# One softmax over three dilated groups, with the weighted sums accumulated in PSUM beside the next head's products

**Profiler page.** The page is one execution under the profiler, slowest core; times in us unless marked ns, Lnnn a source line. Parts: engine busy times, 40 slices in busy tenths (PEclk is TensorE's granted clock), DMA queues, the critical chain, the costliest instruction groups (busy, mean ns, idle before and its releaser), DMA issues.

```text
span 3455.1 us, 34443 instructions
## 1 busy us (share of the span) xinstructions
PE 2978.4 (86%) x13129; PEld 2348.8 (68%) x13129; DVE 1685.1 (49%) x3025; ACT 1234.0 (36%) x2218; POOL 1081.4 (31%) x736
## 2 busy tenths in 40 slices
PE   6899998997878878797976987887579899999998
PEld 5777776776666657576764754544457788888886
DVE  3544445346455554636464536889954422212224
ACT  2311114344444444443445434554232421212122
POOL 2332223433333342433333232333103332323231
PEclk7999999998989999898987998888899999999998
DMA  6232331312111111112112121000011111111111
GB/s 179 55 98 62 85 86 55 119 50 58 41 54 44 49 37 49 49 37 61 37 49 74 32 73 45 25 1 1 1 49 43 37 46 52 45 54 42 56 40 64
DMA packets 315006, 184.32 MB, mean 53 GB/s; under 512 B 9246, under 2 KB 310234, under 8 KB 314586
## 3 DMA queue, kind: packets, MB, share of 16 engines
q1 hardware_dynamic: 314842, 182.12, 18.4%
HBM read 169.50 MB, written 12.60 MB: 53 GB/s over the span
## 4 chain that ended last, share of the span: by engine, by line
PE 55%; DVE 24%; ACT 8%; issue 6%; DMA 4%; POOL 3%; SPq 0%; DVEq 0%; ACTq 0%; POOLq 0%
PE psum L1101 45%; DVE work_t L1636 3%; DVE top_t L1634 3%; PE psum L1181 1%; DMA w_raw_t<-in_conv_w_in 1%; DVE swp_t L1502 1%; DVE rot_t L1500 1%; ACT swp_t L1814 1%; ACT prob_t L1833 1%; PE psum L1205 1%; DVE qk_t L1507 1%; DVE prob_t L1533 1%; PE psum L1159 1%; ACT swp_t L1813 1%; POOL w_lo_t L2058 1%
## 5 line engine op out<-in xcount | busy, mean ns | idle before, releaser
L1101 PE MATMUL psum<-h_hi_t,w_hi_t 128*128 128x512 f32 x2576 | 1061.9, 412 | 82.4 <-ACT swp_t L1814 38.2
L1101 PE MATMUL psum<-h_lo_t,w_hi_t 128*128 128x512 f32 x2576 | 1024.7, 398 | 0.0
L1101 PE MATMUL psum<-h_hi_t,w_lo_t 128*128 128x512 f32 x2576 | 1023.9, 397 | 0.0
L2058 POOL TENSOR_TENSOR w_lo_t<-w_raw_t,w_hi_t 128x1024 fp32r<-128x1024 f32 (+4 forms) x223 | 481.6, 2160 | 1684.8 <-ACT w_hi_t L1728 1684.8
L1101 PEld LDWEIGHTS psum<-h_hi_t,w_hi_t 128*128 128x128 f32 x2576 | 498.2, 193 | 205.3 <-ACT swp_t L1814 42.5
L1101 PEld LDWEIGHTS psum<-h_hi_t,w_lo_t 128*128 128x128 f32 x2576 | 495.9, 193 | 108.5
L1101 PEld LDWEIGHTS psum<-h_lo_t,w_hi_t 128*128 128x128 f32 x2576 | 497.9, 193 | 101.1 <-issue 4.4
L1728 ACT ACTIVATE w_hi_t<-w_raw_t 128x1024 fp32r<-128x1024 f32 (+4 forms) x223 | 211.0, 947 | 505.8 <-DMA w_raw_t<-in_conv_w_in 241.5
L1451 DVE SCALAR_TENSOR_TENSOR x_t<-psum,mod_t,x_t 128x512 f32<-128x512 f32 x128 | 95.9, 750 | 305.5 <-PE psum L1101 305.4
L1813 ACT ACTIVATE swp_t<-psum 64x512 f32<-64x512 f32 x96 | 57.1, 595 | 377.4 <-DVE rot_t L1500 377.3
L1634 DVE MAX8 top_t<-work_t 128x8 f32<-128x384 f32 (+5 forms) x192 | 171.3, 892 | 5.0
(11 more groups left out here) (232 smaller groups left out, 4512.1 us busy)
## 6 DMA issues: line engine op xcount, KB each, us to landing
w_raw_t<-in_dil_w_in SPq DMA_DIRECT2D x64, 512.0 KB, 4.5
w_raw_t<-in_ada_w SPq DMA_DIRECT2D x48, 512.0 KB, 5.7
w_raw_t<-in_f_w_in SPq DMA_DIRECT2D x44, 512.0 KB, 3.8
w_raw_t<-in_conv_w_in SPq DMA_DIRECT2D x32, 512.0 KB, 4.4
w_raw_t<-in_w_mod SPq DMA_DIRECT2D x32, 512.0 KB, 5.6
w_own_t<-in_w_mod SPq DMA_DIRECT2D x16, 512.0 KB, 7.4
x_park<-x_t SPq DMA_DIRECT2D x2, 4096.0 KB, 13.0
x_t<-x_park SPq DMA_DIRECT2D x16, 512.0 KB, 3.8
```

Of the source, the lines that this page charges most:

```text
L1101: done = e.matmul(bank_of(room), wp[:, s, k, :], ap[:, k, half_of(h)], start=(k == 0 and i == 0), stop=(k == kt - 1 and i == 2))
L2058: e.tensor_tensor(w_lo[:, s, 0:kt, :], w_raw[:, n % RAW, 0:kt, :], w_hi[:, s, 0:kt, :].bitcast(F32), ALU.subtract).then_inc(*up("w_lo", n))
```

**Old kernel.**

| what | before |
| --- | --- |
| time, median of 3 runs | 3457.63 us |
| the profiled execution's own time | 3456.86 us |
| its span | 3455.1 us |
| TensorE matmul busy over the span | 2978.4 us (86%) |
| VectorE, ScalarE, GpSimd busy | 1685.1, 1234.0, 1081.4 us |
| the chain that ended last | PE 55%, DVE 24%, ACT 8%, issue 6%, DMA 4% |
| a dilated-stage weight block, issue to landing | 4.5 us |

**Computes.**

```python
def dilated_mixer(h, w_in, w_out, cos, sin):
    q, k, v, z = jnp.split(h @ w_in, [G * E, 2 * G * E, 2 * G * E + E], axis=-1)
    q = apply_rope(q.reshape(B, S, G, H, Dh), cos, sin)
    k = apply_rope(k.reshape(B, S, G, H, Dh), cos, sin)
    ...
    for g in range(G):
        o, lse = banded_attention(to_strided(q[:, :, g], r)[:, :, :, None],
                                  to_strided(k[:, :, g], r), to_strided(v, r), half)
        ...
    wts = jax.nn.softmax(jnp.stack(lses, axis=0), axis=0)
    o = jnp.sum(wts[..., None] * jnp.stack(outs, axis=0), axis=0)
    y = o.reshape(B, S, E).astype(h.dtype) * jax.nn.silu(z)
    return y @ w_out
```

**Patch.** Each group now keeps its exponentials unscaled (ten bundles of score tiles a head, each in a buffer of its own). The maxima and sums of all three groups are turned by TensorE, sent through DRAM so that the groups' different token orders line up, mixed on 8 partitions, sent back through DRAM, and turned again into one factor for each row and group. The scaled probabilities of all three groups then add up in the same two PSUM banks, and the gate reads them from there. A calendar gives each step a turn; a head has 32 turns (four to a weight block), and a head's scaling, transposes and sums lie in the turns of the next head. Rope's buffers are doubled, and its last two operations come one turn later. The block order within a head changes, two modulation sums share one PSUM bank and one addition, and the last head's tail is interleaved with the first seven of eight k tiles of the output product.

```diff
+        ropes = [Item(w_in, (G_RATES * n + g) * HEADS + hd) for g in range(G_RATES) for n in range(2)]
+        mods = [Item(ada_w, 6 * hd + n, False) for n in range(2 * G_RATES)]
+        if hd == 0:
+            items += ropes[:2] + mods[:2]
+        for n in range(2 if hd == 0 else 0, 2 * G_RATES):
+            items += [ropes[n], mods[n]]
         items += [Item(w_in, 2 * G_RATES * HEADS + hd), Item(w_in, (2 * G_RATES + 1) * HEADS + hd)]
...
+def tiles_of(j):
+
+    if j < 8:
+        return j // 4, [2 * (j % 4), 2 * (j % 4) + 1], 2 * P
+    return 2, list(range(4 * (j - 8), 4 * (j - 8) + 4)), P
+
+
+def chunk_slots(j):
 
     out = []
-    for u in range(2):
-        for a, n, ch in tile_plan(g, 2 * p + u)[3]:
-            out.append((u, len(out), n, ch, a))
+    g, tiles, width = tiles_of(j)
+    for u, t in enumerate(tiles):
+        for a, n, ch in tile_plan(g, t)[3]:
+            out.append((u, len(out), n, ch, u * width + a))
     return out
...
                 self.after_product(role, key, h)
+                if role == "rope":
+                    self.turn += 1
+                    for make in self.calendar.pop(self.turn):
+                        make()
...
+        if role == "rope":
+            n = self.n_ropes
+            self.n_ropes += 1
+            self.calendar.setdefault(self.turn + 1, []).insert(0, lambda: self.add("rope_sum", *key, h, n))
...
-        banks, s_banks = self.ring([(0,), (1,), (2,)]), self.ring([(3,), (4,)])
-        t_banks, o_banks = self.ring([(5,), (6,)]), self.ring([(7,)])
+        banks, st_banks = self.ring([(0,), (1,), (2,)]), self.ring([(3,), (4,), (5,)])
+        o_banks = self.ring([(6, 7)])
...
+        o_room, paired = {}, []
+
+        def scores(hd, j):
+            self.add("scores", hd, j, self.take(st_banks, "s_max", hd, j, len(tiles_of(j)[1]) - 1))
+
...
+        def values(hd, j):
+            if j == 0:
+                o_room[hd] = self.take(o_banks, "gated", hd, NH - 1)
+            self.add("values", hd, j, o_room[hd])
...
+            self.add("v_turn", hd, t, self.take(st_banks, "v_tok", hd, t))
...
+        def mod_sums():
+            c = paired.pop(0)
+            self.add("mod_sums", c, self.n_sums_read % SUMS, self.take(st_banks, "mod", c + 1))
+            for a in range(2):
+                self.acc_free[(self.n_sums_read + a) % SUMS] = ("mod_part_read", c + 1)
+            self.n_sums_read += 2
...
+        def at(turn, make, *args):
+            self.calendar.setdefault(turn, []).append(lambda: make(*args))
+
+
+        def enter(hd):
+            b = TURNS * hd
+            for j in range(BUNDLES):
+                at(b + (10, 12, 14, 16, 18, 20, 22, 24, 26, 28)[j], scores, hd, j)
+                at(b + 37 + j, self.add, "scale", hd, j)
+                at(b + 38 + j, p_turn, hd, j)
+                at(b + 40 + j, values, hd, j)
+            for n in range(G_RATES):
+                at(b + 13 + 8 * n, mod_sums)
+            for t in range(len(VALUE_TURNS)):
+                at(b + 28 + t, v_turn, hd, t)
+            at(b + 30, lambda: self.add("stat_turn", hd, self.take(st_banks, "stat_rows", hd)))
+            at(b + 31, self.add, "stat_gather", hd)
+            at(b + 33, self.add, "mix", hd)
+            at(b + 35, self.add, "share_gather", hd)
+            at(b + 36, lambda: self.add("share_turn", hd, self.take(st_banks, "share", hd)))
+            at(b + 51, lambda: self.add("gate", hd, o_room[hd]))
...
+                if gi == 0:
+                    self.product_pair(wide_banks, src, [("rope", (0, n)) for n in range(2)], False)
+                    enter(0)
+                    self.turn = 8
...
                 for n in range(2):
+                    if g == 0 and n == 0:
...
                     self.product(banks, src, "rope", gi, n)
...
+                    modulation(6 * KD + 6 * hd + 2 * g + n)
+            self.product(banks, src, "dil_v", hd)
+            self.product(banks, src, "dil_z", hd)
...
+        st_banks[0][:] = [(4,), (5,)]
...
+        out_ring = self.all_rooms = self.ring([(b,) for b in range(8)])
+        blocks = [self.take_block() for _ in range(2)]
+        rooms = {}
+        for h in range(NH):
+            for k in range(KD - 1):
+                self.add("dil_y", k, h)
+            for d, n in enumerate(blocks):
+                rooms[h, d] = self.take(out_ring, *self.read_by("out", ("dil", d), h))
+                for k in range(0, KD - 1):
+                    self.add("mul", n, h, k, k + 1, rooms[h, d], ("d",))
+                    if k % 2:
+                        self.next_waiting()
+        while self.calendar:
             self.next_waiting()
-            if len(todo) > 1 and ("gate", todo[0]) in self.steps:
-                self.add("dil_y", todo.pop(0))
-        for k in todo:
-            self.add("dil_y", k)
-        out_ring = self.all_rooms = self.ring([(b,) for b in range(8)])
-        self.product_pair(out_ring, ("d",), [("out", ("dil", 0)), ("out", ("dil", 1))], True)
+        self.calendar = None
+        for h in range(NH):
+            self.add("dil_y", KD - 1, h)
+        for h in range(NH):
+            for d, n in enumerate(blocks):
...
-        o_g = [area.sb(f"o_g{g}", [P, T]) for g in range(G_RATES)]
-        l_g = [area.sb(f"l_g{g}", [P, T]) for g in range(G_RATES)]
-        rot, swp = area.sb("rot", [P, HALF]), area.sb("swp", [P, HALF])
-        prob = area.sb("prob", [P, 2, 2, 256])
+        rot, swp = area.sb("rot", [P, 2, HALF]), area.sb("swp", [P, 2, HALF])
+        prob = area.sb("prob", [P, BUNDLES, 4 * P])
         prob_t = area.sb("prob_t", [P, 2, 4, P])
...
+        share = area.sb("share", [P, G_RATES, NT])
+
+        sheet = area.sb("sheet", [P, 2 * G_RATES, P])
+        stat_rows, share_rows = sheet[0:2 * G_RATES * NT, 0:G_RATES, :], sheet[0:G_RATES * NT, G_RATES, :]
+        share_sorted = sheet[0:G_RATES * NT, G_RATES + 1:G_RATES + 3, :]
+        mix = sheet[64:72, :, :]
...
+        def sorted_by(ap, r):
+
+            return ap if r == 1 else ap.rearrange("p (i e) -> p e i", e=r)
...
+                elif kind == "stat_turn":
+                    hd, room = a
...
+                    q.wait_ge(*at("p_exp", hd, BUNDLES - 1, 3))
+                    both = stat[:, hd % 2, 0:2, :].rearrange("p a b -> p (a b)")
+                    for g, r in enumerate((8, 2, 1)):
+                        done = e.matmul(bank_of(room)[0:2 * G_RATES * NT, g * P:(g + 1) * P], both, sorted_by(ident[:, :], r),
+                                        start=True, stop=True)
+                    done.then_inc(*up("stat_turned", hd))
+                elif kind == "share_turn":
+                    hd, room = a
...
+                    q.wait_ge(*at("share_sorted", hd))
+                    for g, rows in enumerate((share_sorted[:, 0, :], share_sorted[:, 1, :], share_rows)):
+                        done = e.matmul(bank_of(room)[:, g * n:(g + 1) * n], rows, ident[0:n, 0:n], start=True, stop=True)
+                    done.then_inc(*up("share_turned", hd))
...
+                    hd, j, room = a
...
+                    q.wait_ge(*at("p", hd, j))
+                    for u, s, n, _, c0 in chunk_slots(j):
+                        done = e.transpose(blocks_of(room)[0:n, s, :], prob[:, j, c0:c0 + n], ident[:, :])
+                    done.then_inc(*up("p_turn", hd, j))
...
+                    r = STRIDES[g]
...
+                    for u, s, n, ch, _ in chunk_slots(j):
+                        t = tiles[u]
+
+                        if g == 0:
+                            parts = [(bank_of(room)[:, P * t:P * t + P], 0, P)]
+                        elif g == 1:
+                            parts = [(psum[:, room.banks[t % 2], :].rearrange("p (i c) -> p c i", c=r)[:, t // 2, :], 0, P)]
+                        else:
+                            parts = [(psum[:, b, :].rearrange("p (i c) -> p c i", c=r)[:, t, :], P // 2 * n_b, P // 2)
+                                     for n_b, b in enumerate(room.banks)]
+                        for to, q0, n_q in parts:
+                            done = e.matmul(to, v_tok[g][0:n, ch, :], prob_t[0:n, j % 2, s, q0:q0 + n_q],
+                                            start=(s == 0 and j in (0, 2)), stop=(j == BUNDLES - 1 and s == 3))
...
+                    if b > 1:
+                        q.wait_ge(*at("qk", *rope_keys[b - 2]))
+                    e.tensor_tensor(rot[:, b % 2, :], bank_of(room), cos[:, half_of(h)], ALU.mult).then_inc(*up("rope_cos", gi, j, h))
+                elif kind == "rope_sum":
+                    gi, j, h, b = a
+                    r, per = STRIDES[gi % G_RATES], HALF // STRIDES[gi % G_RATES]
+                    sines, cosines = swp[:, b % 2, :], rot[:, b % 2, :]
                     q.wait_ge(*at("rope_swap", gi, j, h))
-                    e.tensor_tensor(swp[:, :], swp[:, :], sin[:, half_of(h)], ALU.mult).then_inc(*up("rope_sin", gi, j, h))
...
```

(152 more changed lines are left out.)

333 lines of the change are left out of this document (124 added, 209 removed).

**Effect.** The edit saved 5.8% of the run time.

The kernel after takes 3256.32 us (median of four runs, 3253.93 to 3268.65) against 3458.46 us before, a ratio of 0.9423 with a 95% interval of 0.9398 to 0.9447: 202 us less. The profiled execution is the longest of the four (3268.65 us, span 3266.9 us).

A forecast was written before the change was run, and what follows sets the result against it. TensorE was taken to set the dilated stage's pace, with gaps from order. From 3457.6 us, 208 us for eight heads (26 us each) and 15 us for the tail were subtracted: 3235 us, range 3165 to 3330 us.

The forecast's parts named there:

- TensorE's idle time in a head: Steady head of the dilated stage: the change addresses 24.9 us of 27.64 us idle, of which 18 us counted as gained.
- its busy time and clock: TensorE in a steady head: 5 us counted of 7.6 us spreading work, plus 3 us for a clock above 0.91.
- from order, not from load: TensorE's gaps in a steady head, 27.64 us, come from order, as VectorE is busy 85.26 of 159.29 us.
- the weighing that VectorE loses: VectorE in each head: the change takes the weighing away; no saving in us was given for it.
- rope's doubled buffers: Products' wait in a head for a bank that rope's swap reads: 5.1 us, among the 24.9 us of idle time addressed.
- the saving of 26 us a head eight times: All heads of the dilated stage: 23 us plus 3 us for the clock, times 8 heads, 208 us.
- The tail's 15 us: After the last head: 84 output matmuls, 19.5 us, move into the 70.59 us hole; 15 us counted as gained.
- The rival: Exchange through DRAM exposed in each head, some 36 us: 10 us a head slower, about 3520 us; chance of slower 0.05.

**Why the prediction came close, and which of its steps failed.**

The main cause of the gain is that the old combination of the three groups is gone. With the old order and old buffers kept, and only the combination left out (so that the gate took one group's output), the kernel took 3210.02 us, 247 us less than before; the change as a whole brought 202 us, from 3458.46 to 3256.32 us. About half of the 247 us, 117, came with VectorE's 24 operations a head alone (3341.84 us without them). The other 130 came with the spreading of the log denominators over the partitions and what goes with it. Of the 20 us a head between those two kernels, 8.7 are TensorE's busy time, about what the spreading's own matmuls take (8.3 us), and 11.3 its idle time; there the trace shows TensorE waiting 5.8 us for GpSimd's diagonals, and the diagonals delaying a modulation sum, the weight buffer that it frees, and so the next load. How these parts share the 130 us is not separated by a run, nor is what the work behind gains by moving up in the queue of waiting work.

The rest is a balance. The new order with the sums in PSUM, measured with the mixing of the groups left out on both sides, is worth 49 us (3210.02 to 3161.46 us), and the exchange through DRAM that replaces the combination costs 95 us (3161.46 to 3256.32 us). 247 + 49 - 95 = 201 us. The three are measured along this one path, and parts do not simply add: 24 VectorE operations a head cost 117 us in the old order, and 24 like them, at other places, 75 in the new.

Step by step:

- That TensorE's idle time in a head, 27.64 us, would fall by 18 us held in size: 8.27 us stay, so 19.4 went. That its busy time and clock would give 8 us a head held too: busy time fell by 10.1 us while the granted clock rose from 0.91 to 0.96. The head came to 129.78 us, where 133 was forecast. The sizes are better than their reasons, as the next two points show, so this is luck in part.
- The reason given for those gaps, "from order, not from load", failed: load counts too. The old order without the combination had 9.18 us of idle time, and the forecast named the weighing that VectorE loses without a price for it. VectorE was busy for only 85.26 of 159.29 us a head, but 54.16 us of that lay in one stretch of 78.47 us, which also held 22.11 of TensorE's 27.64 idle us (the row below, from the trace before: us, then busy us of PE, PEld, DVE, ACT and POOL, clock, DMA share, GB/s). Each engine works through the list in order, so rope, scores and scaling stood there behind the weighing. When 24 operations like it were put back into the new order, a head grew from 129.78 to 139.75 us.

```profile
1228.35:1306.82 78.47, 56.36 (x222) 43.58 (x222) 54.16 (x76) 32.99 (x56) 33.55 (x22) 0.85 0.20 54
```

- Counting 5.1 us for rope's doubled buffers failed. With one buffer the changed kernel took 3259.36 us, the same. The wait for a bank that the swap reads came with the combination, as it vanished when that was left out with one buffer kept.
- Taking the saving of 26 us a head eight times failed, and this is the miss of the total. Seven heads follow another, one every 158.6 us before and 129.5 us after (from the starts of successive heads), which saves 204 us. The first head has no earlier combination to lose, and it grew by 21 us: the products' whole stretch, less seven such periods, is 99 us before (1209.4 - 7 x 158.6) and 120 us after (1026.5 - 7 x 129.5). Its first products are now rope's, and VectorE waits 19.0 us for the tables, which land at 628.73 us; before, they were values and gate, which need none. Behind that wait ScalarE and GpSimd split the next weight block late, and TensorE stood 25.1 us for it (29.1 us with the like wait for the block after). No run puts the old first products back, so this part is read from the trace.
- The tail's 15 us, for output products moved into the hole behind the last head, held in size by luck and failed in its reason. From the end of the last full product to the first whole output block it went from 78.75 to 65.69 us, 13 us less. But no output matmuls were moved into it: of the 96 that the first two output blocks need, the tail of before holds all already (97 records of that line, the last of them the next block's first), and the tail after 96. The old plan, too, ran seven of eight k tiles ahead of the last gate; what shrank is TensorE's idle time in the tail, from 29.90 to 17.98 us.
- The rival, an exchange through DRAM exposed at 36 us a head, did not come about. The head without the exchange lasts 116.86 us, so 129.78 - 116.86 = 12.9 us a head are exposed, 8.3 us of them as one gap. It is still the largest loss in the new stage. About a third of it is not the way through DRAM but SyncE's order: with two weight loads issued ahead of the shares' transfers the kernel took 3225.95 us, 30 us less.

Together, 204 - 21 + 13 = 196 us, and between its entry and the end of the output blocks the stage did go from 1355.87 to 1160.25 us, 195.6 us less. The medians moved by 202 us; the profiled execution after issued the stage's first transfer 7.1 us later than before (611.6 for 604.5 us), where the kernel after with one rope buffer, whose code ahead of the stage is the same, issued it at 605.3 us, so that is scatter ahead of the change. The forecast of 3235 us was 21 us low, about what the first head lost.

**What to carry to other kernels.**

An engine that is busy for half of the time can still set the pace, if its work lies in one stretch of its order ahead of what the limiting engine waits for: look at the stretch and not only at the share, and leave the work out once to learn its price before designing what replaces it. Where a wait names a buffer, look at what made the buffer's reader late before doubling the buffer. When a small exchange through DRAM is put into a queue's order, place the large prefetches that are already free to go ahead of its waits.

**What the runs showed of the hardware that was not expected.**

Some of VectorE's operations take several times as long when GpSimd works beside them. In the trace after, two scalings of 128x256 take 0.60 us together when GpSimd is idle, and 2.77 and 4.37 us when its split of a weight block begins at about the same time; rope's multiplication that reads PSUM took 0.68 to 0.69 us in all its 96 executions (the timeline of VectorE and of GpSimd: start us, us, what):

```profile
1156.24 0.60 DVE L1660 TENSOR_SCALAR prob_t<-prob_t,share_t 128x256 f32<-128x256 f32 x2
1158.94 2.77 DVE L1660 TENSOR_SCALAR prob_t<-prob_t,share_t 128x256 f32<-128x256 f32 x2
...
1175.85 4.37 DVE L1660 TENSOR_SCALAR prob_t<-prob_t,share_t 128x256 f32<-128x256 f32 x2
```

```profile
1159.22 2.37 POOL L2122 TENSOR_TENSOR w_lo_t<-w_raw_t,w_hi_t 128x1024 fp32r<-128x1024 f32 x1 [9.81 <-ACT w_hi_t L1809]
...
1175.80 2.36 POOL L2122 TENSOR_TENSOR w_lo_t<-w_raw_t,w_hi_t 128x1024 fp32r<-128x1024 f32 x1 [9.09 <-ACT w_hi_t L1809]
1178.12 1.95 POOL L2130 TENSOR_TENSOR w_raw_t<-w_raw_t,silu_c_t 128x1024 f32<-128x1024 f32 x1
```

The 4.37 us end just behind the second of two GpSimd operations, of 2.36 and 1.95 us.

The Trainium skill, "SBUF — State Buffer", section "Who interferes with whom", says that VectorE's second port pair is shared with GpSimd, that VectorE in a two-port mode and GpSimd lock each other out of it for a whole instruction, and that a VectorE instruction with two inputs from SBUF contends with a GpSimd instruction that reads SBUF; this trace agrees, with 4.37 for 0.60 us, though which mode a scaling ran in cannot be read from the trace. The shared ports make VectorE's true load in a stretch larger than a count of its operations says: the 24 multiplications with two inputs from SBUF that were put back into the new order took 889 ns each on average, where half of the 192 in that run took 693 ns or less and the longest 2383 ns.

Halving a matmul's columns saved nothing here. In the chain of waits of the changed kernel (start us, us, what; each sum stands as two records) four sums of 128 columns take 0.89 us, in the first group (first line) and in the second, and eight of 64 columns, which the third group now needs because its tokens lie in two banks, take 1.73 us:

```profile
1556.38 0.89 PE psum L1271 x8
...
1579.98 0.89 PE psum L1271 x8
...
1584.08 1.73 PE psum L1271 x16
```

Writing the sums to PSUM at a stride of four elements cost nothing that can be seen, as the second group does so and the first, at a stride of one, takes the same 0.89 us. The third group's stride is eight; no run separates it from the halved columns, so which of the two keeps a sum of 64 columns as long as one of 128 stays open.
